# Three plain units instead of four at the head of the FFN stages that follow a layer norm

## The diff under test

`PLAIN` falls from 4 to 3 for the three stages, so unit 3 is made in the seven form. The sums of x in `x_diff` stay in turn 0 of DVE's list. Their high parts move on ACT from turn 1 to turn 0, with the eight in-place shifts of x split as before over that turn and the next; their low parts move on DVE from turn 2 to turn 1. The loads of SyncE follow. An odd number of middle units becomes an even one, so one unit that was unrolled goes into the loop.

```diff
-PLAIN = {"up0a": 6, "up1a": 4, "up2a": 4, "up3a": 4, ...}
+PLAIN = {"up0a": 6, "up1a": 3, "up2a": 3, "up3a": 3, ...}
...
-            for i in range(4):
+            for i in range(3):
                 stream("up2a", i)
...
-            for c in range(DC - 1):
-                stream_seven("up2a", c + 4)
-                store_parts(c)
+            for c in range(DC):
+                stream_seven("up2a", c + 3)
+                if c < DC - 1:
+                    store_parts(c)
...
-                    if i == n - 4:
+                    if i == max(n - 4, 0):
                         for m in (1, 3) if f else (0, 2, 1, 3):
                             x_diff(f, m)
```

More of the change, by code:

```diff
@@ L71 @@
 NORMED = ("pin", "up1a", "up2a", "q", "up3a")
-PLAIN = {"up0a": 6, "up1a": 4, "up2a": 4, "up3a": 4, "up0b": 0, "up1b": 0, "up2b": 0, "up3b": 0}
+PLAIN = {"up0a": 6, "up1a": 3, "up2a": 3, "up3a": 3, "up0b": 0, "up1b": 0, "up2b": 0, "up3b": 0}
 def second(stage, i):
```

## What the kernel has to compute

```python
D_MODEL = 1024
D_FF = 2816
def swiglu(x, w13, w2):
    gate, up = jnp.split(x @ w13, 2, axis=-1)
    return (jax.nn.silu(gate) * up) @ w2
...
x = layer_norm(ALPHA * x + 0.5 * swiglu(x, ffn_w13[layer, 0], ffn_w2[layer, 0]), ...)
```

## Baseline

| what | value |
|---|---|
| measured time, median of 3 | 2223.12 us (2222.16 to 2227.4) |
| profiled execution, its own time | 2224.73 us, span 2223.0 us |
| PE busy / DVE busy / ACT busy | 2104.2 us (95%) / 1434.7 us (65%) / 867.4 us (39%) |
| wait of PE ahead of unit 3, in each of the three stages | 3.2 us, for the low weight part from DVE (t_w_lo, L1807) |
| up2a: end of unit 2 on PE; start of unit 3 | about 999.5 us; 1002.66 us |
| up2a: end of unit 3; end of the product gate by up (L1872) that the first seven-form unit waits for | 1014.97 us; 1015.72 us |
| one silu (L1411) / that product (L1872) / one cast of h (L1415) / low part of h (L1878) | 0.60 / 0.72 / 0.66 / 0.72 us |
| one sum of weight blocks (L1924) / one low split of the seven form (L1929) | 0.69 / 0.69 us |

### Profiler output for the unedited kernel

One profiled execution on the slowest core, in us unless ns is written; L12 is line 12 of the kernel. 1 busy time (PEld: TensorE's weight loads), 2 busy tenths in 40 slices (PEclk: granted clock), 3 DMA queues, 4 the chain that ended last, 5 costly groups with the idle time before them and its releaser, 6 DMA issues.

```text
span 2223.0 us, 43653 instructions
## 1 busy us (share of the span) xinstructions
PE 2104.2 (95%) x16591; PEld 2022.5 (91%) x16591; DVE 1434.7 (65%) x2410; ACT 867.4 (39%) x1521; POOL 224.8 (10%) x240
## 2 busy tenths in 40 slices
PE   7999999979899999999999999999979889999998
PEld 7999999979899999999999999998965588999997
DVE  3483795684786398369639845267645377838955
ACT  2342453343544155255415524222233345514533
POOL 0000002304000000410000041111011040000022
PEclk9999999999999999999999999999979999999999
DMA  4242433222233233324423333567585322333331
GB/s 139 63 133 83 124 119 108 72 61 71 63 96 103 77 97 100 88 67 146 123 87 95 102 88 117 201 204 232 161 274 189 124 76 86 93 88 95 95 101 53
DMA packets 381501, 249.80 MB, mean 112 GB/s; under 512 B 10422, under 2 KB 363038, under 8 KB 381326
## 3 DMA queue, kind: packets, MB, share of 16 engines
q1 hardware_dynamic: 371271, 210.00, 31.9%
q0 software_dynamic: 10096, 37.94, 5.0%
HBM read 230.63 MB, written 22.35 MB: 114 GB/s over the span
## 4 chain that ended last, share of the span: by engine, by line
PE 73%; DVE 12%; DMA 6%; issue 4%; ACT 4%; SPq 1%; POOL 1%; DVEq 0%; ACTq 0%; POOLq 0%
PE pair L752 33%; PE pair L881 25%; PE pair L791 5%; DMA t_w_raw<-in_attn_w_kv 3%; PE pair L1009 2%; DMA t_w_raw<-in_ffn_w 2%; DVE t_w_seven L1929 2%; PE pair L1235 2%; DVE t_w_sum L1924 1%; PE pair L764 1%; DVE t_w_lo L1807 1%; ACT t_w_hi L1365 1%; DVE t_c L1933 1%; DVE t_u_sum L2216 1%; DVE t_u L1933 1%
## 5 line engine op out<-in xcount | busy, mean ns | idle before, releaser
L881 PE MATMUL pair<-t_x_diff_hi,t_w_seven 128*128 128x272 f32 x1960 | 409.9, 289 | 0.0
L1807 DVE TENSOR_TENSOR t_w_lo<-t_w_raw,t_w_hi 128x1024 fp32r<-128x1024 f32 (+2 forms) x152 | 233.0, 1533 | 199.4 <-ACT t_w_hi L1365 194.0
L1365 ACT ACTIVATE t_w_hi<-t_w_raw 128x1024 fp32r<-128x1024 f32 (+2 forms) x152 | 177.2, 1170 | 464.1 <-PE pair L752 388.7
L881 PEld LDWEIGHTS pair<-t_x_diff_hi,t_w_seven 128*128 128x128 f32 x1960 | 320.2, 188 | 0.0
L752 PE MATMUL pair<-t_h_lo,t_w_hi 128*128 128x272 f32 x1232 | 254.8, 288 | 0.0
L752 PE MATMUL pair<-t_h_hi,t_w_lo 128*128 128x272 f32 x1232 | 254.6, 288 | 0.0
L752 PE MATMUL pair<-t_h_hi,t_w_hi 128*128 128x272 f32 x1232 | 254.4, 288 | 0.0
L881 PE MATMUL pair<-t_x_hi,t_w_seven 128*128 128x272 f32 x1120 | 240.7, 294 | 12.9 <-DVE t_c L1933 11.5
L881 PE MATMUL pair<-t_x_diff_lo,t_w_seven 128*128 128x272 f32 x840 | 241.7, 288 | 0.0
L881 PEld LDWEIGHTS pair<-t_x_hi,t_w_seven 128*128 128x128 f32 x1120 | 184.5, 188 | 25.0 <-issue 13.4
L752 PEld LDWEIGHTS pair<-t_h_hi,t_w_hi 128*128 128x128 f32 x1232 | 193.2, 188 | 0.0
(11 more groups left out here) (315 smaller groups left out, 4918.3 us busy)
## 6 DMA issues: line engine op xcount, KB each, us to landing
t_w_raw<-in_ffn_w SPq DMA_DIRECT2D x280, 256.0 KB, 3.1
t_w_raw<-in_ffn_w SPq DMA_DIRECT2D x64, 704.0 KB, 4.6
t_w_raw<-in_ffn_w SPq DMA_DIRECT2D x36, 512.0 KB, 3.8
t_cached<-in_cache_kv_w POOLq DMA_DIRECT2D x16, 1024.0 KB, 8.9
t_cached_v<-in_cache_kv_w POOLq DMA_DIRECT2D x16, 1024.0 KB, 9.5
t_w_raw<-in_attn_w_kv SPq DMA_DIRECT2D x24, 512.0 KB, 8.0
t_w_raw<-in_attn_w_q SPq DMA_DIRECT2D x12, 512.0 KB, 4.1
scratch_bias_rows<-scratch_bias_row SPq DMA_DIRECT2D x12, 384.0 KB
```

The costliest lines, as they stand in the source:

```text
L881: m = nc.tensor.matmul(out[:, 0:HALF], w[:, k, :], b, start=start and k == 0 and j == 0, stop=k == 3 and j == 2, skip_group_check=not start)
L1365: nc.scalar.activation(whi[s][:, 0:KT[stage], :], raw[s][:, 0:KT[stage], :], ACT.Copy) \
L1807: nc.vector.tensor_tensor(wlo[s][:, 0:k, :], raw[s][:, 0:k, :], whi[s][:, 0:k, :].bitcast(F32), ALU.subtract).then_inc(lo_made[s], 1)
```

## Forecast, written ahead of the run

PE was taken to bound the stages; 4.7 us lost in up2a and 3.1 us each in up1a and up3a, about 11 us, plus about 1.5 us a stage for slower matmuls, made 15 us: 2238 us, range 2230 to 2245.

## Measured

Slower: a run takes 0.51% more time than it did.

The changed kernel takes 2239.13 us (median of 12 runs, 2231.82 to 2246.33) against 2225.43 us before (12 runs in all, 2222.16 to 2232.4). The ratio is 1.0051, with a 95% interval of 1.0037 to 1.0066: about 11 us slower (0.0051 x 2225; 8 to 15 us by the interval). The two medians lie 13.7 us apart, inside that interval. The profiled execution took 2231.82 us, its span 2229.7 us.

A forecast was written before the change was run, and what follows sets the result against it.

The forecast's parts named there:

- The wait, from the rows of before: Ahead of up2a's first seven-form unit: PE stands for 10 us where it stood for 3.2 and 0.75 us.
- The balance: In up2a: seven form begins 6.1 us sooner but has one 10.83 us unit more, 4.7 us lost; three stages about 11 us.
- its last term: Matmuls running slower after a long wait: about 1.5 us a stage added, bringing about 11 us to 15 us.
- The way to the other side: DVE's low parts and weight sums done during unit 2: wait near 3 us, 2217 us; faster by over 0.3%: 0.04.

## Review

### Why the prediction was right

The forecast was 2238 us (2230 to 2245); measured were 2239.13 us, by the ratio of the runs 0.51% (0.37 to 0.66%) above the kernel before. That the two lie 1.1 us apart is partly luck: the forecast added 15 us to the 2223.12 us of the first three runs, the kernel before came to 2225.43 us over twelve, and the slowdown itself is about 11 us (8 to 15).

- **The main cause.** The first seven-form unit waits for the product gate by up of the last plain unit, and in DVE's list that product stands behind the low parts of the x sums, the sums of the unit's first weights and three of their splits, which wait for ACT in turn. Before, the plain unit 3 ran on TensorE meanwhile. With that unit gone TensorE stands 31.2 us in three waits of about 10.4 us. With the shifts of x moved off ACT's line and the weight sums into a gap of DVE, the waits fell to 19.3 us in all, and the kernel took 2224.46 us, 1.0004 of the kernel before with an interval of 0.9987 to 1.0021: no loss is left that these runs could tell from nothing, although the unit count stays changed. With 72 matmuls whose results nobody reads put into the wait, so that TensorE kept its clock in two of the three stages, the kernel still took 1.004 of the time before: the clock is not the main cause.
- **What stays open.** By the kernel's code the first of the unit's seven block products needs x itself, the parts of one weight block and that product; the low parts of the x sums are needed only from the second block product on. How much of the wait goes if DVE makes the product earlier was not run.
- **The wait, from the rows of before.** The forecast laid each engine's own list out in order with the durations from the trace and came to a wait of 10 us in place of 3.2 and 0.75 us in up2a. Measured: 10.3 us there, 10.7 us in up1a and 10.3 us in up3a.
- **The balance.** Forecast for up2a: the seven form begins 6.1 us sooner, and one unit of 10.83 us more. Measured in up2a: the head, from the first sum of x on DVE to the first matmul of the seven form, went from 35.38 to 29.35 us (6.0 sooner), and the body, from there to the weights of the down product, from 74.42 to 86.14 us (11.7 more). Over three stages the heads give 20.8 us and the bodies take 34.2 us, a loss of 13.4 us in one profiled execution (4.2, 5.7 and 3.5 us in up1a, up2a and up3a, where the forecast without its last term had 3.1, 4.7 and 3.1); the timed ratio says about 11 us.
- **Why the cheaper unit didn't pay.** A unit in the seven form costs TensorE 10.83 us against 12.31 us plain, and that gain of 1.5 us is there. But the plain unit's 12.3 us were covered time: work that had to be done anyway ran behind them. Taking the unit away saved the 12.3 us and the waits of 3.2 and 0.86 us around it, and laid 10.4 us bare.
- **The term that was too large.** The forecast added 1.5 us a stage, 4.5 us in all, for matmuls that run slower after a long wait. The clock did fall to half, and the first seven-form unit of up2a took 12.74 us, 1.9 us more than the 10.83 us of a later one. But in the kernel before, at a granted clock of 1.00, that unit took 12.27 us too, as TensorE stood 1.20 us in it for a sum of DVE. The slower matmuls mostly filled this wait: the first units of the three stages took 37.7 us together against 36.8 before. With 72 matmuls whose results nobody reads put into the long wait, 2.35 us came back behind it in the three stages, though in up1a the clock fell even so. So the term was worth about 1 to 2.4 us in all, not 4.5.
- **The way to the other side.** It was that the low parts of x and the weight sums get done while unit 2 still runs, with 2217 us. Its condition was that ACT's shifts take no turn ahead of silu. With the shifts moved behind it the wait only fell to 7.9 us, not to 3, and the kernel took 2228.24 us (1.0021, interval 1.0005 to 1.0038); DVE's own list, 4.9 us of low parts above all, still lay behind unit 2.

The Trainium skill, page "TensorE: Matmul & The Clock Gate", section "Architectural detail: the array is 16× 32×32, not 1× 128×128", says that ACT and DVE take their queues strictly in order. The trace agrees: DVE stood for 5.53 us ahead of one product while its weight sums waited further down, and the same sums ran in that stretch once they stood ahead of the product in its list.

### What to carry to other kernels

Before a slower piece of work is taken out, ask what runs behind it on the other engines: its price is what it costs its own engine less what it covers. Lay out each engine's list in program order, with durations from the trace, up to the instruction that the next stage waits for; here that gave the new wait within 0.7 us. If the list won't fit into what is left, reorder it first: 2.65 us of shifts that nothing waited for yet stood ahead of a silu that DVE and then TensorE waited for.

### What the runs showed of the hardware

- TensorE's granted clock in the changed kernel was 1.00 up to 1002 us, with TensorE idle from 998, then 0.50 until it rose between 1012 and 1013 us; new matmuls had begun at 1008.2. In the kernel before, a wait of 3.2 us was followed by such a fall in up1a and up3a (0.51 and 0.58 in windows of 3 us) but not in up2a. With 72 matmuls put into the long wait, the 1.8 us that were left of it in up1a were followed by a fall (0.56), the 1.4 us in up2a and up3a were not. The two levels are 2.4 and 1.2 GHz. The Trainium skill, page "TensorE: Matmul & The Clock Gate", section "Wait — 56ns, not 53.3ns?", puts matmuls at the lower level N columns over 1.2 GHz apart, which makes 227 ns for 272 columns, an estimate; the trace agrees, with starts at 614.07, 614.30 and 614.52 us in up1a of the changed kernel.
- What half the clock costs has to be read against the same unit at full clock: in up2a the first seven-form unit took 12.74 us partly at 0.50, 12.27 us at 1.00 with a wait of 1.20 us in it, and 10.83 us is what a later unit without such a wait took.
- Two profiled executions can differ by 5 us in a stretch that no change touched (the first 584 us here, with 0.51 against 0.83 granted clock at 80 to 90 us), so the two profiles are compared by the stages' own lengths.
